# Projections of the first three layers: feature-major tiles in split passes, and the convolution taps on other turns

**Profiler page.** The page is one execution under the profiler, slowest core; times in us unless marked ns, Lnnn a source line. Parts: engine busy times, 40 slices in busy tenths (PEclk is TensorE's granted clock), DMA queues, the critical chain, the costliest instruction groups (busy, mean ns, idle before and its releaser), DMA issues.

```text
span 3208.8 us, 52392 instructions
## 1 busy us (share of the span) xinstructions
PE 3126.4 (97%) x20214; PEld 2703.2 (84%) x20214; DVE 2030.7 (63%) x3684; ACT 1216.4 (38%) x1861; POOL 92.0 (3%) x133
## 2 busy tenths in 40 slices
PE   8989999999999999999999999999899999999999
PEld 3559999986689987898999999887688999999887
DVE  2566556544455522589966666786669976666687
ACT  1245445430444411313444444432521444444433
POOL 0200000000000000021000000000012000000000
PEclk8999999999999999999999999999999999999999
DMA  7443554542635532344666666674244666666674
GB/s 275 147 168 132 184 187 167 185 149 86 235 116 187 185 129 83 106 152 164 236 237 204 207 205 216 227 236 141 73 145 139 222 230 216 224 208 204 209 247 164
DMA packets 190666, 579.62 MB, mean 181 GB/s; under 512 B 16912, under 2 KB 61968, under 8 KB 185904
## 3 DMA queue, kind: packets, MB, share of 16 engines
q1 hardware_dynamic: 185552, 542.08, 50.0%
q10 hardware_dynamic: 4608, 33.56, 2.5%
q0 software_dynamic: 352, 1.90, 0.2%
HBM read 542.87 MB, written 34.60 MB: 180 GB/s over the span
## 4 chain that ended last, share of the span: by engine, by line
PE 90%; DVE 4%; ACT 2%; issue 1%; DMA 1%; PEld 0%; POOL 0%; SPq 0%; ACTq 0%; DVEq 0%; PEldq 0%; POOLq 0%
PE ps L1154 29%; PE ps L1236 28%; PE ps L933 5%; PE ps L1437 5%; PE ps L880 4%; PE ps L1410 3%; PE ps L1460 3%; PE ps L936 2%; PE ps L1144 2%; PE ps L1034 1%; PE ps L885 1%; PE ps L1019 1%; PE ps L815 1%; DVE cols L2375 1%; ACT arena L1752 1%
## 5 line engine op out<-in xcount | busy, mean ns | idle before, releaser
L2440 DVE TENSOR_TENSOR w_split<-ring,w_split 128x1024 fp32r<-128x1024 f32 (+1 forms) x691 | 845.5, 1225 | 612.2 <-ACT w_split L1884 611.4
L1884 ACT ACTIVATE w_split<-ring 128x1024 fp32r<-128x1024 f32 (+1 forms) x691 | 729.6, 1058 | 733.9 <-PE ps L1236 462.2
L1154 PE MATMUL ps<-x_split,w_split 128*128 128x256 f32 x7968 | 1002.9, 284 | 2.8 <-DVE w_split L2440 1.7
L1154 PEld LDWEIGHTS ps<-x_split,w_split 128*128 128x128 f32 x7968 | 986.4, 192 | 20.3 <-DVE w_split L2440 2.4
L1236 PE MATMUL ps<-w_split,h_split 128*128 128x512 f32 (+1 forms) x4056 | 958.8, 391 | 4.8 <-DVE w_split L2440 2.9
L1236 PEld LDWEIGHTS ps<-w_split,h_split 128*128 128x128 f32 (+1 forms) x4056 | 748.8, 188 | 154.1 <-DVE w_split L2440 5.2
L1944 ACT ACTIVATE arena<-ps 128x256 f32<-128x256 f32 (+1 forms) x256 | 98.4, 384 | 500.0 <-PE ps L1154 371.2
L1437 PE MATMUL ps<-x,ring 128*128 128x256 f32 x864 | 194.8, 381 | 0.0
L1437 PEld LDWEIGHTS ps<-x,ring 128*128 128x128 f32 x864 | 162.7, 191 | 20.9
L933 PE MATMUL ps<-arena,ring 128*128 128x512 f32 (+1 forms) x416 | 149.8, 516 | 5.1 <-ACT arena L1714 4.0
L933 PEld LDWEIGHTS ps<-arena,ring 128*128 128x128 f32 x416 | 79.6, 192 | 66.1 <-issue 60.4
(11 more groups left out here) (299 smaller groups left out, 2454.9 us busy)
## 6 DMA issues: line engine op xcount, KB each, us to landing
ring<-in_peer_u SPq DMA_DIRECT2D x256, 512.0 KB, 3.3
ring<-in_peer_v SPq DMA_DIRECT2D x256, 512.0 KB, 4.2
ring<-in_ffn_in SPq DMA_DIRECT2D x132, 512.0 KB, 3.2
ring<-in_ada SPq DMA_DIRECT2D x96, 512.0 KB, 5.1
ring<-in_ffn_out SPq DMA_DIRECT2D x66, 512.0 KB, 3.2
spread_rows<-arena ACTq DMA_DIRECT2D x32, 1024.0 KB, 4.0
arena<-spread_rows SPq DMA_DIRECT2D x20, 1536.0 KB, 8.3
ring<-in_pq SPq DMA_DIRECT2D x32, 512.0 KB, 3.2
```

The source lines that it names most:

```text
L1154: last = mm(dst, w_split[:, w, wp, at:at + P], rhs[rp], start=(first and i == 0), stop=(final and i == 2), skip_group_check=shared)
L1884: f(w_split[0:rows, w, 0, :], ring[0:rows, slot, :], ACT.Copy).then_inc(w_high, 1)
L2440: v.tensor_tensor(w_split[0:rows, w, 1, :], ring[0:rows, slot, :], w_split[0:rows, w, 0, :].bitcast(F32), ALU.subtract).then_inc(w_low, 1)
```

**Starting point.**

| | us |
|---|---|
| time, median of 3 | 3206.82 |
| the profiled execution, its time | 3210.57 |
| its span | 3208.8 |
| TensorE busy | 3126.4 (97%) |
| VectorE busy | 2030.7 (63%) |
| ScalarE busy | 1216.4 (38%) |
| granted TensorE clock, mean | 0.989 |
| chain of waits: TensorE | 90% |
| L1724, ScalarE root in layer 0, mean of one | 0.687 |
| L2167, VectorE scaling in layer 0, mean of one | 0.750 |

**Computes.**

```python
# layer 0 (mixer_ab) and layer 1 (mixer_cd): context and latent tokens together
p = jnp.concatenate([hc, h], axis=1) @ w_in          # [512, 1024] @ [1024, 1536 or 2816]
# layer 0: q, k, v, u;  q and k: RMS norm over 64 features, then rotary positions on the latent half
# layer 1: q, k, v, and u, which goes into a gated convolution of 31 taps (conformer_conv)
# layer 2 (second_block, i == 0)
z = x @ mlstm_w_in[j]                                # [256, 1024] @ [1024, 3336]
# q, k, v, o, the gates g (log-sigmoid, running sums), and xq
```

**Patch.** 44 feature tiles are computed in split passes. In layers 0 and 1 these are all feature tiles but the first; where a tile has 512 columns, the context half stays one float32 product and the latent half goes through `passes`. In layer 2 all 20 feature tiles change. The latent input is split into `x_split`, ScalarE makes `high` of a tile three tiles ahead, and VectorE makes `low` between its other work. Layer 1's taps become one per query tile and three per key tile. The diff, cut to its core:

```diff
+def split_tiles(l):
+    return [n for n, (_, _, _, form) in enumerate(project_tiles(l)) if form == FEATURES and (n or l > 1)]
+def split_place(l, n):
+    return split_tiles(l).index(n) % SPLIT
...
+            def project_split(l):                       # TensorE, layer 2
...
+                    if form == FEATURES:
+                        pe.wait_ge(w_low, base + splits.index(n) + 1)
+                        for k in range(KD):
+                            if n == 0:
+                                split_ready(k)
+                            last = passes(pair[:, n % 2, 0:T], b[3], k * P, [x_split[:, i, k, :] for i in range(2)],
+                                          k == 0, k == KD - 1)
...
             def project_early(l):                       # TensorE, layers 0 and 1
...
+                def split_product(n, b):
+                    _, t0, nt, _ = tiles[n]
+                    if n >= 2:
+                        pe.wait_ge(early_out, out0 + n - 1)
+                    if nt > T:
+                        w = ring[:, b[0], :].rearrange("p (k c) -> p k c", k=KD)
+                        for k in range(KD):
+                            mm(pair[:, n % 2, 0:T], w[:, k, :], hT[:, k, 0:T], start=(k == 0), stop=(k == KD - 1))
+                    pe.wait_ge(w_low, split_before(f"project{l}") + split_tiles(l).index(n) + 1)
+                    for k in range(KD):
+                        if n == split_tiles(l)[0]:
+                            split_ready(k)
+                        last = passes(pair[:, n % 2, nt - T:nt], split_place(l, n), k * P,
+                                      [x_split[:, i, k, :] for i in range(2)], k == 0, k == KD - 1)
+                    last.then_inc(block_used, 1)
...
             def project_early(l):                       # ScalarE, layers 0 and 1
...
+                splits = split_tiles(l) if l in (0, 1) else []
+                def high(n):
+                    place.at = product_block(l, n)
+                    slot, turn, _, _ = ring_block(product_block(l, n))
+                    act.wait_ge(filled[slot], (turn + 1) * 16)
+                    if splits.index(n) >= SPLIT:
+                        act.wait_ge(block_used, product_block(l, splits[splits.index(n) - SPLIT]) + 1)
+                    f(w_split[:, split_place(l, n), 0, :], ring[:, slot, :], ACT.Copy).then_inc(w_high, 1)
+                if splits:
+                    high(1)
+                    for k in range(KD):
+                        act.wait_ge(mod_ready if l else lat_ready, k + 1)
+                        f(x_split[:, 0, k, :], hT[:, k, T:2 * T], ACT.Copy).then_inc(x_high, 1)
+                    n_x[0] += 1
+                    high(2)
                 for n, (j, _, nt, _) in enumerate(project_tiles(l)):
                     act.wait_ge(block_used, product_block(l, n) + 1)
                     f(proj[:, j, 0:nt], pair[:, n % 2, 0:nt], ACT.Copy).then_inc(early_out, 1)
+                    if n + SPLIT in splits:
+                        high(n + SPLIT)
                     if l == 0 and n < len(ROPE[0]):
...
             def project_early(l):                       # VectorE, layers 0 and 1
...
+                def taps(i):
+                    if not splits:
+                        return 2 * i
+                    return i if i <= 6 else 6 + 3 * (i - 6)
+                if splits:
+                    low(1)
+                    for k in range(KD):
+                        dve.wait_ge(x_high, KD * n_follow[0] + k + 1)
+                        v.tensor_tensor(x_split[:, 1, k, :], hT[:, k, T:2 * T], x_split[:, 0, k, :].bitcast(F32),
+                                        ALU.subtract).then_inc(x_low, 1)
+                    n_follow[0] += 1
+                    low(2)
+                    if l == 1:
+                        for n in range(3, 7):
+                            low(n)
...
                 for i in range(len(ROPE[l])):
+                    if l == 0 and i + SPLIT in splits:
+                        low(i + SPLIT)
+                    if l == 1 and i + 7 in splits:
+                        low(i + 7)
...
-                        conv_taps(2 * i, 2 * i + 2)
+                        conv_taps(taps(i), taps(i + 1))
                         rotate(l, i)
...
             def gates():                                # VectorE, layer 2
+                lows(0, SPLIT)
...
+                lows(3, 5)
                 dve.wait_ge(gates_a, 1)
                 log1p(lf, e, t1, t2)
+                lows(5, 6)
...
+                lows(6, 7)
                 dve.wait_ge(gates_v, 2)
...
+                lows(7, len(splits))
                 dve.wait_ge(gates_p, 2)
```

More of the change, by code:

```diff
@@ L255, in after_output @@
     return t * (unit + 1) + (first_block(stage) + 3 * unit + 1)
+def split_tiles(l):
+    return [n for n, (_, _, _, form) in enumerate(project_tiles(l)) if form == FEATURES and (n or l > 1)]
+def split_place(l, n):
+    return split_tiles(l).index(n) % SPLIT
 def split_before(stage):
     total = 0
-    for name, tensor, n, *_ in WEIGHTS:
+    for name, tensor, n, *lo in WEIGHTS:
         if name == stage:
             return total
+        if tensor in ("ab_in", "cd_in"):
+            total += lo[0] in split_tiles(int(name[-1]))
+        if tensor == "ml_in":
+            total += len(split_tiles(2))
         if name.startswith("out"):
@@ L606, in rg_tiles, with ring_block @@
                     proj[0:RB, 16:24, T:2 * T], mixed[0:RB, 0:8, T:2 * T]]
+        def ring_block(seq):
+            return seq % R, seq // R, seq, seq % SPLIT
         block = ctx.enter_context(nc.Block())
@@ L892, in project, with one @@
                     n_out[1] += n // 2
+            def project_split(l):
+                base, splits = split_before(f"project{l}"), split_tiles(l)
+                def one(n, b):
+                    _, t0, nt, form = project_tiles(l)[n]
+                    if n_out[n % 2] + n // 2:
+                        pe.wait_ge(tile_out[n % 2], n_out[n % 2] + n // 2)
+                    if form == FEATURES:
[5 more added lines that the diff above has]
+                                          k == 0, k == KD - 1)
+                    else:
+                        wait_filled(b)
+                        w = ring[:, b[0], :].rearrange("p (k c) -> p k c", k=KD)
+                        for t in range(nt // P):
+                            for k in range(KD):
+                                last = mm(pair[:, n % 2, t * P:(t + 1) * P], x[:, LAT, k, t * P:(t + 1) * P], w[:, k, :],
+                                          start=(k == 0), stop=(k == KD - 1))
+                    last.then_inc(block_used, 1)
+                tiles = len(project_tiles(l))
+                for n in range(tiles):
+                    place.steps(pe, 1, 1, lambda _, par, b: one(n, b[0]))
+                n_out[0] += (tiles + 1) // 2
+                n_out[1] += tiles // 2
+                n_split[0] += 1
             def head_norms():
@@ L921, in product @@
                     wait_filled(b)
+                    if l in (0, 1) and n in split_tiles(l):
+                        split_product(n, b)
+                        return
                     if n >= 2:
@@ L986, in project_early @@
                     n_mean[0] += len(ROPE[0])
+                n_split[0] += l in (0, 1)
                 leave()
@@ L1547, in _ @@
                     gates()
-                    project(x[:, LAT, :, :], PROJECT[2])
+                    project_split(2)
                 else:
@@ L1599, in _ @@
             place = RingPlace()
-            n_unit, n_hid, n_sq, n_follow = [0], [0], [0], [0]
+            n_unit, n_hid, n_sq, n_follow, n_x = [0], [0], [0], [0], [0]
             f = nc.scalar.activation
@@ L1622, in project, with project_split @@
                     done += n
+            def project_split(l):
+                tiles, splits, first = project_tiles(l), split_tiles(l), first_block(f"project{l}")
+                def high(n):
+                    if n in splits:
+                        place.at = first + n
+                        place.steps(act, 1, 1, lambda _, par, b: high_of(b[0], SPLIT - 1))
+                for n, (j, _, nt, _) in enumerate(tiles):
+                    act.wait_ge(block_used, first + n + 1)
+                    f(proj[:, j, 0:nt], pair[:, n % 2, 0:nt], ACT.Copy).then_inc(tile_out[n % 2], 1)
+                    if n + SPLIT < len(tiles):
+                        high(n + SPLIT)
             def memory(l):
@@ L1862, in shifted_input @@
                 before = token_x_before(token_norm_of(name))
-                if n_follow[0]:
-                    act.wait_ge(x_low, KD * n_follow[0])
+                if n_x[0]:
+                    act.wait_ge(x_low, KD * n_x[0])
                 for k in range(KD):
@@ L2057, in second_layer_rest @@
                 normed_kept("hidden11")
+                before = token_x_before(token_norm_of("hidden11"))
+                for k in range(KD):
```

(38 more changed lines are left out.)

**Predicted.** TensorE was taken to bound the projections. Layer 0's wait +36 us, its tiles -5, the clock +6, layers 1 and 2 -13 sum to +24, giving 3230 us, range 3202 to 3252.

**After the run.** The kernel now needs 0.75% more time.

The kernel after the change takes 3232.94 us (median; 3232.48 to 3234.01) against 3207.82 for the kernel before, measured beside it: a ratio of 1.0075, 95% interval [1.0061, 1.0089]. It is 25 us slower. The profiled execution took 3232.48 us, its span is 3230.5 us, the mean granted clock 0.986.

The account below looks back on a forecast made before the run.

Parts of the forecast that it names:

- The wait: Layer 0: ScalarE's wait for a late fetch holds up TensorE, +8 us in four turns, +4 in one, 36 us.
- The clock: TensorE: pauses like those in layer 0 may also lower its granted clock, put at 6 us.
- The tiles' gain: Projections of layers 0 to 2: each of 44 changed tiles gives back 0.5 us; 4 to 5, 7 and 10 us.

**Why the prediction was right.**

The kernel was forecast at 3230 us and measured at 3232.94; the forecast rise of 23 us was one of 25. The cause is the one that was forecast: in layer 0 a weight copy that ScalarE makes too early holds up TensorE. That the number came so close is in part luck. Layer 0 lost 44.2 us where 37 had been forecast, layers 1 and 2 gained 19.4 in their stages where 13 had been, and the two errors cancelled.

**The main cause.** In layer 0 ScalarE copies the weights of product n+3 ahead of the Square of tile n and the root of tile n-1. Two other blocks lie between products, so that block is nine places ahead in a ring of six, and its fetch begins only when product n+1 is done. Square and root then stand behind a wait that they don't need, and TensorE stands behind them. With the change whole, layer 0's projection ended 44 us later, and `partner` came some 10 us after a product's end; in a later turn of the same trace, with a split tile but no copy to wait for, it came after 1.96 us. With the copy alone moved behind Square and root, two tiles ahead, the kernel took 3183.2 us: the 50 us between the two are the price of copying so early and so far ahead, with every split tile and every copy still there. What the place and what the distance is worth by itself isn't shown.

ScalarE's part in this is that of a queue: the trace shows Square starting at 90.63 us, as the copy that began at 89.67 and took 1.06 came to its end, though its own input had lain ready for a turn. The Trainium skill says the same in "PSUM — Partial Sum Buffer", section "Engine vs sequencer instructions": the queues of ScalarE, VectorE and GpSimdE are strictly first in, first out. The trace agrees, with 16.67 us of waiting at that copy.

**The wait, forecast at 36 us: 4 too low.** The chain was put at 3.5 + 1.06 + 0.63 + 0.7 + 3.35 + 0.75, about 10 us from a product's end to `partner` where it had been 1.9, so 8 us more in four turns, and 4 us in one more. The trace has 10.2 us in one of the four. With the pauses filled by matmuls that nothing reads, which takes the clock out, layer 0's projection ended 40.2 us later than with the copies moved. One of the four turns has a table load of 1.28 us on ScalarE in the chain, which the forecast left out:

```profile
70.53 1.28 ACT L1827 ACT_TABLE_LOAD   x1
```

**The clock, put at 6 us: 3.4 too low.** Context products, means and partners took 15.4 us longer at the lowered clock, part of it inside the waits; filling the pauses gave back 9.4 us in layer 0 and 7.6 in the whole time. The clock fell in each pause, in which TensorE had only the ada products and one mean, and rose again within the next product. The Trainium skill describes this in "TensorE: Matmul & The Clock Gate", section "HAM oscillation — how this bites in real kernels": a wait for a transfer between tiles lets the gate close, and each next tile starts at the low clock. The trace agrees: 0.52 in the pause, 0.57 in the product behind it, 1.00 after.

**The tiles' gain, put at 0.5 us each: nearly right.** In layer 2 a tile went from 3.46 to 2.90 us between neighbours, 0.56. Layer 0 got 5.4 us from its nine tiles once the wait was gone (3.8 in another trace with the copies moved), and 5 had been forecast. Layer 1's projection gained 6.0 us and layer 2's 8.7, where 5.5 and 7.5 had been forecast. In layer 2 one wait of 2.46 us, for a subtraction that stood behind the gate arithmetic on VectorE, is already taken off; 2.5 had been put on it. These are TensorE's lines of the kernel after the change; the idle time in brackets is the wait that had been charged:

```profile
748.66 3.10 PE L1222 MATMUL ps<-x_split,w_split 128*128 128x256 f32 x24 [1.53 <-DVE x_split L2288]
...
1192.35 20.45 PE L1222 MATMUL ps<-x_split,w_split 128*128 128x256 f32 x168 [2.46 <-DVE w_split L2585]
```

The first is layer 1's first split tile, where 1.5 us had been forecast.

**The term that was missing.** Behind layer 2's projection the kernel before runs for some 13 us at the half clock, and with the projection split it hardly does: the stage is 4.7 us shorter there, and 6.3 in four other traces with the projection split. The forecast has no term for it. With layer 2 put back to whole products in the kernel with the copies moved, the time rose by 14.6 us, more than the 8.7 of its projection, and the half clock returned. This and the 1.7 us more from the tiles in layers 1 and 2 are what cancelled the 7 us too few in layer 0. The other 3 us by which the two traces differ lie in stages that the change doesn't touch, and other traces of these kernels differ there by as much.

**What didn't matter.** Moving the convolution taps: with two taps put back in every turn the kernel took 3234.2 us, and layer 1's projection the same 96.3 us as with the taps moved.

**What to carry to other kernels.**

When work is put ahead of its use on an engine that issues in order, count in blocks of the ring, not in tiles: here "three tiles ahead" was nine blocks in a ring of six, and the wait held up everything behind it on that engine, 16.67 us at one copy. Put a copy for later behind the work that somebody waits for now, and no further ahead than the ring reaches; the two together turned 25 us of loss into some 25 us of gain here. And a pause on TensorE can cost more than its length. Each of the five turns with waits of 3.9 to 4.8 us had a slow product behind them (5.9 us in place of 3.6 in one), 9.4 us in all, while behind single waits of 1.5 and 2.5 us in layers 1 and 2 the granted clock stayed at 1.00.

**What was not expected of the hardware.**

After the same short pause behind layer 2's projection (0.5 us), three traces with the projection in whole float32 products show a granted clock of 0.50 to 0.52 over some 12 us of unbroken matmuls, and five with split passes show 1.00, but for one with a dip of some 5 us at 0.66. TensorE was busy and at full clock up to the pause in all of them. Why the kind of product that ran until some 15 us earlier should make this difference isn't shown.
